# An expert stage that gathers two tables: alternating gathers, a shorter second ring, and coefficients in groups of four

### What is the reference?

```python
def peer_ffn(h, w_query, sub_keys, u_tab, v_tab):
    ...
        q = (hb @ w_query).reshape(bsz, PEER_BLOCK, PEER_HEADS, 2, half)
        s = jnp.einsum("bthpd,hpnd->bthpn", q, sub_keys).astype(jnp.float32)
        s1, i1 = lax.top_k(s[..., 0, :], PEER_TOPK)          # PEER_TOPK = 16
        s2, i2 = lax.top_k(s[..., 1, :], PEER_TOPK)
        cand = (s1[..., :, None] + s2[..., None, :]).reshape(bsz, PEER_BLOCK, PEER_HEADS, ncand)
        cidx = (i1[..., :, None] * PEER_NKEYS + i2[..., None, :]).reshape(bsz, PEER_BLOCK, PEER_HEADS, ncand)
        top, pos = lax.top_k(cand, PEER_TOPK)
        eidx = jnp.take_along_axis(cidx, pos, axis=-1)
        gate = jax.nn.softmax(top, axis=-1)
        act = jax.nn.gelu(jnp.einsum("bthkd,btd->bthk", u_tab[eidx], hb).astype(jnp.float32))
        coef = (gate * act).astype(hb.dtype)
        return jnp.einsum("bthk,bthkd->btd", coef, v_tab[eidx])
...
    for l in range(DEPTH):                                   # DEPTH = 2
    ...
        x = x + peer_ffn(rms_norm(x, ffn_norm[l]), peer_w_query[l], peer_sub_keys[l], peer_u[l], peer_v[l])
```

### What was edited?

The `v` ring has 8 buffers instead of 16. GpSimd issues the gathers of the two tables in turn, with `v` four experts behind `u`. GELU and coefficients are done for four experts at a time, each group after the first dot product of the next. The selection of the next step's experts no longer waits until the matmuls of the step before are done, but until ScalarE has written all 16 diagonals of this step.

```diff
--- before.py
+++ after.py
@@ -1536,7 +1536,10 @@
                 v.inc(nc.vector.tensor_tensor(xs, xs, K.ps[:, u, :], ALU.add))
 
 
-RING_U, RING_V = 8, 16
+RING_U, RING_V = 8, 8
+GROUP = 4
+GROUPS = PK // GROUP
+V_BEHIND = 4
 
 
 def select_experts(K, v, dve, sc, S, idx, gate):
@@ -1713,20 +1716,27 @@
 
             def body(c, turn, _, last):
                 lv = LoopSteps(K, dve)
+
+                def coefficients(par, q):
+                    cs = slice(q * GROUP, (q + 1) * GROUP)
+                    dve.wait_ge(K.gelu_done, turn * 2 * GROUPS + par * GROUPS + q + 1)
+                    nc.vector.scalar_tensor_tensor(coef[par][:, cs], gl[:, cs], rden, ex[par][:, cs],
+                                                   ALU.mult, ALU.mult).then_inc(K.coef_done, 1)
+
                 for par in range(2):
+                    dve.wait_ge(K.soft_done, turn * 2 + par + 1)
+                    lv.link(nc.vector.reciprocal(rden, den[par]))
                     for k in range(PK):
                         g = par * PK + k
 
                         dve.wait_ge(K.u_arrived[g % RING_U], (l * (NT * PAIRS) + turn) * (16 * 2 * PK // RING_U) + 16 * (g // RING_U + 1))
                         nc.vector.scalar_tensor_tensor(ub[g % RING_U], ub[g % RING_U], 1.0, row(h3, c),
                                                        ALU.mult, ALU.mult, accum_out=dots[:, k:k + 1]).then_inc(K.u_free, 1)
-
-                    dve.wait_ge(K.soft_done, turn * 2 + par + 1)
-                    lv.link(nc.vector.reciprocal(rden, den[par]))
-                    dve.wait_ge(K.gelu_done, turn * 2 + par + 1)
-                    nc.vector.scalar_tensor_tensor(coef[par], gl, rden, ex[par], ALU.mult, ALU.mult).then_inc(K.coef_done, 1)
-
-                    dve.wait_ge(K.v_free, turn * 2 * PK + RING_V + par * PK)
+                        if k % GROUP == 0 and k:
+                            coefficients(par, k // GROUP - 1)
+                    coefficients(par, GROUPS - 1)
+
+                    dve.wait_ge(K.diag_done, turn * 2 * PK + (par + 1) * PK)
                     dve.wait_ge(K.scored, turn * 2 + par + 2)
                     lv.link(nc.vector.tensor_copy(sc, K.ps[:, 7 - par, 0:256]))
                     select_experts(K, lv, dve, sc, S, idx[1 - par], gate[1 - par])
@@ -1740,20 +1750,22 @@
             with pool.Fori(0, NT * PAIRS) as turn:
                 for par in range(2):
                     pool.wait_ge(K.selected, turn * 2 + par + 1)
-                    for k in range(PK):
-                        g = par * PK + k
-                        pool.wait_ge(K.u_free, turn * 2 * PK + g + 1)
-                        pool.sem_inc(K.tick, 1)
-                        pool.indirect_dma_start(ub[g % RING_U], None, K.dram["peer_u"],
-                                                bass.IndirectOffsetOnAxis(idx[par][:, k:k + 1], 0)
-                                                ).then_inc(K.u_arrived[g % RING_U], 16)
-                    for k in range(PK):
-                        g = par * PK + k
-                        pool.wait_ge(K.v_free, turn * 2 * PK + g + 1)
-                        pool.sem_inc(K.tick, 1)
-                        pool.indirect_dma_start(vb[g % RING_V], None, K.dram["peer_v"],
-                                                bass.IndirectOffsetOnAxis(idx[par][:, k:k + 1], 0)
-                                                ).then_inc(K.v_arrived[g % RING_V], 16)
+                    for k in range(PK + V_BEHIND):
+                        if k < PK:
+                            g = par * PK + k
+                            pool.wait_ge(K.u_free, turn * 2 * PK + g + 1)
+                            pool.sem_inc(K.tick, 1)
+                            pool.indirect_dma_start(ub[g % RING_U], None, K.dram["peer_u"],
+                                                    bass.IndirectOffsetOnAxis(idx[par][:, k:k + 1], 0)
+                                                    ).then_inc(K.u_arrived[g % RING_U], 16)
+                        if k >= V_BEHIND:
+                            j = k - V_BEHIND
+                            g = par * PK + j
+                            pool.wait_ge(K.v_free, turn * 2 * PK + g + 1)
+                            pool.sem_inc(K.tick, 1)
+                            pool.indirect_dma_start(vb[g % RING_V], None, K.dram["peer_v"],
+                                                    bass.IndirectOffsetOnAxis(idx[par][:, j:j + 1], 0)
+                                                    ).then_inc(K.v_arrived[g % RING_V], 16)
 
         @block.scalar
         def _(act):
@@ -1779,11 +1791,13 @@
                     step = turn * 2 + par
                     act.wait_ge(K.selected, step + 1)
                     nc.scalar.activation(ex[par], gate[par], ACT.Exp, bias=negm[par], accum_out=den[par]).then_inc(K.soft_done, 1)
-                    act.wait_ge(K.u_free, turn * 2 * PK + RING_U + (par + 1) * PK)
-                    nc.scalar.activation(gl, dots, ACT.Gelu_apprx_tanh).then_inc(K.gelu_done, 1)
-                    act.wait_ge(K.coef_done, step + 1)
                     for k in range(PK):
                         g = par * PK + k
+                        if k % GROUP == 0:
+                            cs = slice(k, k + GROUP)
+                            act.wait_ge(K.u_free, turn * 2 * PK + RING_U + g + GROUP)
+                            nc.scalar.activation(gl[:, cs], dots[:, cs], ACT.Gelu_apprx_tanh).then_inc(K.gelu_done, 1)
+                            act.wait_ge(K.coef_done, turn * 2 * GROUPS + g // GROUP + 1)
                         act.wait_ge(K.v_free, turn * 2 * PK + RING_V + g - 3)
                         nc.scalar.activation(diag[k % 4], ident, ACT.Copy, scale=coef[par][:, k:k + 1]).then_inc(K.diag_done, 1)
                         if last and par == 0 and k == at_query - 2:
```

### What does the profiler show before the change?

The page is one execution under the profiler, slowest core; times in us unless marked ns, Lnnn a source line. Parts: engine busy times, 40 slices in busy tenths (PEclk is TensorE's granted clock), DMA queues, the critical chain, the costliest instruction groups (busy, mean ns, idle before and its releaser), DMA issues. The chain is left out here.

```text
span 4023.5 us, 40343 instructions
## 1 busy us (share of the span) xinstructions
PE 3170.5 (79%) x10524; PEld 1743.6 (43%) x10524; DVE 2566.6 (64%) x6022; ACT 1044.5 (26%) x2258; POOL 2011.4 (50%) x2052
## 2 busy tenths in 40 slices
PE   7988775787878787887889787758787877878787
PEld 5648453333334333333355484533343333334333
DVE  1755735677676767677527457356767677776765
ACT  2341222222222222222223413222222222222222
POOL 0000002777777777777600000037777777777775
PEclk9988887888988888888999888878888898889888
DMA  3100122999999999999821001239999999999998
GB/s 128 53 0 1 42 105 91 408 407 408 407 404 409 409 407 409 409 409 407 356 98 46 1 1 42 105 138 408 409 409 409 402 409 409 407 407 409 407 408 330
DMA packets 312005, 1138.90 MB, mean 283 GB/s; under 512 B 33520, under 2 KB 39664, under 8 KB 308720
## 3 DMA queue, kind: packets, MB, share of 16 engines
q0 software_dynamic: 294912, 1073.87, 67.2%
q1 hardware_dynamic: 17008, 63.92, 4.3%
HBM read 1135.56 MB, written 2.10 MB: 283 GB/s over the span
## 5 line engine op out<-in xcount | busy, mean ns | idle before, releaser
L1830 PE MATMUL ps<-arena 128*128 128x512 f32 x4096 | 1948.9, 631 | 594.1 <-ACT arena L1788 594.1
L1747 POOL DMA_INDIRECT arena<-in_peer_u,arena x1024 | 1030.9, 1007 | 1670.2 <-issue 977.7
L1721 DVE SCALAR_TENSOR_TENSOR arena<-arena 128x1024 f32<-128x1024 f32 x1024 | 1253.5, 1226 | 675.8 <-DMA arena<-in_peer_u,arena 630.7
L1830 PEld LDWEIGHTS ps<-arena 128*128 128x128 f32 x4096 | 815.1, 203 | 1614.9 <-issue 1573.9
L1754 POOL DMA_INDIRECT arena<-in_peer_v,arena x1024 | 980.3, 957 | 312.4 <-issue 291.4
L1788 ACT ACTIVATE arena<-arena 128x128 f32<-128x128 f32 x1024 | 391.2, 400 | 1180.6 <-PE ps L1830 1151.0
L420 PE MATMUL ps<-arena 128*128 128x512 f32 x448 | 196.8, 596 | 4.4 <-PEq L223 4.4
L1783 ACT ACTIVATE arena<-arena 128x16 f32<-128x16 f32 x64 | 13.9, 218 | 698.0 <-DVE arena L1721 698.0
L423 PE MATMUL ps<-arena 128*128 128x212 f32 (+3 forms) x768 | 165.5, 371 | 0.0
L423 PEld LDWEIGHTS ps<-arena 128*128 128x128 f32 x768 | 142.9, 190 | 21.7 <-issue 5.1
L1653 PEld LDWEIGHTS ps<-arena 128*128 128x128 f32 x1088 | 135.0, 196 | 34.2 <-issue 34.1
(11 more groups left out here) (367 smaller groups left out, 3048.5 us busy)
## 6 DMA issues: line engine op xcount, KB each, us to landing
arena<-in_w_in SPq DMA_DIRECT2D x18, 1024.0 KB, 4.7
arena<-in_peer_u,arena POOLq DMA_INDIRECT x1024, 6.6
arena<-in_peer_v,arena POOLq DMA_INDIRECT x1024, 6.7
arena<-in_w_out SPq DMA_DIRECT2D x2, 4096.0 KB, 13.4
arena<-in_peer_wq SPq DMA_DIRECT2D x2, 4096.0 KB, 13.6
arena<-in_w_in SPq DMA_DIRECT2D x4, 848.0 KB, 9.7
arena<-in_w_in SPq DMA_DIRECT2D x2, 1120.0 KB, 5.1
arena<-in_w_in SPq DMA_DIRECT2D x2, 1040.0 KB, 5.5
```

Of the source, the lines that this page charges most:

```text
L1721: nc.vector.scalar_tensor_tensor(ub[g % RING_U], ub[g % RING_U], 1.0, row(h3, c), ALU.mult, ALU.mult, accum_out=dots[:, k:k + 1]).then_inc ...
L1747: pool.indirect_dma_start(ub[g % RING_U], None, K.dram["peer_u"], bass.IndirectOffsetOnAxis(idx[par][:, k:k + 1], 0)).then_inc(K.u_arrived ...
L1830: done = nc.tensor.matmul(K.ps[:, n, :], diag[k % 4], vb[g % RING_V][:, n * 512:(n + 1) * 512], start=False, stop=True, skip_group_check=True)
```

### How fast was the old version?

| | |
|---|---|
| median of 3 runs | 4036.75 us (4031.79 to 4036.94) |
| span of the profiled execution | 4023.5 us |
| TensorE busy | 3170.5 us, 79% |
| VectorE busy | 2566.6 us, 64% |
| GpSimd busy | 2011.4 us, 50% |
| ScalarE busy | 1044.5 us, 26% |
| software DMA queue (the gathers) | 1073.87 MB, 67.2% of 16 engines' span |
| matmuls on `v` rows, L1830 | 4096, 1948.9 us busy |
| gathers of `u`, L1747 | 1024, 6.6 us from issue to landing (median) |
| gathers of `v`, L1754 | 1024, 6.7 us from issue to landing (median) |

### What happened to the run time?

Run time went up by 24.3%.

The changed kernel takes 5011.14 us (median of 3 runs, 5008.77 to 5020.29) against 4036.75 us. The ratio is 1.2427, 95% interval 1.2405 to 1.2449. The profiled execution spans 5007.0 us, 983.5 us more than before.

A forecast was written before the change was run, and what follows sets the result against it. The DMA engines were taken to bound expert retrieval (share 1.02, 408 GB/s). A period of 53.9 us, 12.5 us more over 62 transitions, gave 4037 + 775 - 12 = 4800 us, range 4670 to 4980.

The forecast's parts named there:

- Exposed selection: Expert retrieval, each step: VectorE's selection, 10.2 us, loses cover, as only gathers of experts 11 to 15, 6.5 us, remain behind.
- The new wait on this step's diagonals: Between last dot product and selection: waiting for the last diagonal, 1.3 us landing, 1.8 matmuls, 0.8 diagonal and hand-overs, together 3.9 us.
- The start on an empty queue: Each step, from a selection's end to the first dot product on a queue not filled: 6.3 us.
- The pace of the gathers: Between a step's first and last dot product: 26 gathers at 1.29 us each, 33.5 us.
- The end of a layer and the lower clock: At each layer's end TensorE's lag of about 7 us goes, some 12 us back; bubbles may lower TensorE's clock.

### Why the prediction had the cause right and the time too low

The main cause is the order of the gathers. The experts of the next step are selected on VectorE only after the last dot product of a step, and in the kernel before 16 gathers of `v` stood behind that dot product and kept GpSimd and the DMA queue busy meanwhile. With the two tables in turn only five stand there. With the order alone changed, and ring, coefficients and waits left as they were, the kernel took 4964.1 us against 4043.0 us for the kernel before, measured beside it: 921 of the 968 us that the whole change costs; its short ring and groups of four together gave about 60 us back, and its new wait cost about 107 us. In the changed kernel GpSimd waits 62 times for the end of a selection, 831.7 us together, which it did not do before. With `v` twelve, eight and four experts behind `u`, its idle time ahead of the `u` gathers rose by 58, 371 and 690 us and the kernel took 4187, 4651 and 4964 us.

**Exposed selection.** Forecast: selection, 10.2 us, is no longer covered. Right: 10.0 us, and the queue runs dry in every step (DMA share 0.80 instead of 1.02).

**The new wait on this step's diagonals.** Forecast: selection starts 3.9 us after the last dot product begins. Measured 4.0 us, where the kernel before had 1.9 us. With the old wait put back alone the kernel took 4904.6 us instead of 5011.1 us.

**The start on an empty queue.** Forecast 6.3 us from the selection's end to the first dot product, read at the start of the first expert stage. Measured 5.3 us. At the start of the stage GpSimd's first gather itself took 1.83 us, beside VectorE's work for the normalised rows, and inside the stage it takes 0.94 us. The rows of the kernel before:

```profile
674.07 3.68 DVE L1710 SCALAR_TENSOR_TENSOR arena<-arena 128x1024 f32<-128x1024 f32 x3
674.47 1.83 POOL L1747 DMA_INDIRECT arena<-in_peer_u,arena  x1 [674.02 <-issue]
```

This put 62 us too much into the sum. Another 9 us of the sum are a slip: the 6.3 us were read from the start of the selection's last instruction and the selection's 10.2 us up to its end, so its 0.15 us are in every step twice.

**The pace of the gathers: the step that failed.** Forecast: 26 gathers between first and last dot product at 1.29 us each, as if the DMA engines alone set that pace and would go on at it, 33.5 us. Measured 37.6 us, 1.44 us a gather: 4.1 us a step, 254 us over 62 steps, and the 1 us gained at the start and smaller differences leave a period of 56.9 instead of 53.9 us. The sum with it is 4037 + 62 x 15.7 - 12 = 4998 us; the measured time is 5011 us. These are averages of one stretch; over all 62 steps the spread is 38.0 us, 4.5 us above the forecast. That exposed selection sets the loss was right, and this term was mis-sized, enough to put the time 31 us above the range. Two things make it up. First, GpSimd's issue is as close to the limit as the transfers are: it issues a gather in 0.94 us and starts the next 0.30 us later, and in the kernel before nothing else stands between them inside a stage. A gather started during a dot product is held until it ends, and with dot products that come one for every two gathers, many start in the middle of one; the gathers took GpSimd 192 us more. With the dot products cut to a quarter of their columns the mean `v` gather fell from 1146 to 955 ns, the spread from 37.6 to 35.3 us, and the kernel took 4849.7 us. Second, a queue that starts empty in each step fills again: the time from issue to dot product goes from 4.3 us for the first `u` gather of a step to 6.2 us for the last, 1.9 us that a full queue doesn't pay. The transfers themselves were no slower: with the short dot products, once the queue had filled, 20 gathers of the two tables in turn took 25.7 us, 1.29 us each.

The Trainium skill, SBUF — State Buffer, section "Who interferes with whom", states that a VectorE instruction with two SBUF inputs contends with a GpSimd instruction that reads SBUF, because its second input comes through a read interface that the two engines share. The trace agrees for these dot products (two SBUF inputs) and gathers (which read their indices from SBUF): the gather's extra time is the dot product's time left minus 0.13 us. Only the gather is seen to wait: 214 of 226 dot products started during a gather and took 1.23 us all the same.

**The end of a layer and the lower clock.** Forecast: 12 us back from TensorE's shorter lag, and perhaps a lower clock. The first came out. From a layer's first dot product to the end of the selection for its last step, 31 transitions, the two layers together took 994 us more, 16.0 us a transition. The profiled span grew by 983.5 us, so the two ends gave about 10 us back. The last matmul on `v` rows ends 10.7 us after a layer's last dot product instead of 34.3 us. The granted clock went from 0.88 to 0.85 in the stretch compared, and no run shows what that cost.

### What carries over to other kernels?

When one engine picks the next addresses only after the last use of the present data, count how much transfer time stands behind that last use: it has to cover the choice and the first new transfer. Reordering two streams so that consumers start earlier takes cover away if the producer of the next addresses is at the end of the same chain. And a pace measured while the queue is full holds only as long as the issuing engine keeps up: when that engine is itself near the limit, look at its gaps and at what can hold it.

### What did the runs show of the hardware that was not expected?

- An indirect gather that GpSimd starts during a 1.23 us dot product on VectorE is held until it ends: extra time = time left - 0.13 us (slope 1.00 over 182 gathers); outside a dot product it took at most 0.95 us between 1000 and 1800 us. A dot product that starts during a gather is not held (214 of 226, 1.23 us).
- In the kernel before the two engines fell into step at 1.28 us, one dot product to one gather, so that the hold was mostly 0.04 us. With one dot product to two gathers they didn't stay in step, and the mean `v` gather went from 957 to 1146 ns.
- With the selection's old wait put back, 2.3 us of waiting went out of each step, 140 us over 62 steps, and the profiled span fell by 87 us only, as the gathers' busy time grew by 56 us, from 2203 to 2259 us.
